# Placing the one-hot gather fills of the expert windows: two runs, or single fills between the experts' matmuls

### What does this kernel compute?

```python
def grouped_moe(x, w_router, w_gate, w_up, w_down):
    ...
    hg = jnp.einsum('bsd,edf->bsef', x, w_gate)
    hu = jnp.einsum('bsd,edf->bsef', x, w_up)
    act = jax.nn.silu(hg) * hu * gates[..., None].astype(x.dtype)
    return jnp.einsum('bsef,efd->bsd', act, w_down)

def reference(...):
    for l in range(DEPTH):
        proj = jnp.einsum('bsd,dn->bsn', x, w_in[l])
        ...                                   # three groups of heads -> mix
        x = layer_norm(DEEPNORM_ALPHA * x + mix, ln1_g[l], ln1_b[l])
        ffn = grouped_moe(x, w_router, w_gate[l], w_up[l], w_down[l])
        x = layer_norm(DEEPNORM_ALPHA * x + ffn, ln2_g[l], ln2_b[l])
    return x
```

### What does the change do?

The fills are cut and placed anew. There are 44 in place of 40: 4 for pair 0, 4 for pair 1, 4 for the gates, 16 for pairs 2 to 4 and 16 for pairs 5 to 7. Those of pair 0 stay ahead of front 0. Each other fill stands alone behind two of the four k-steps of a unit pair (a "half"): those of pair 1 in front 0, those of the gates and of pairs 2 to 4 in front 1 and the first four halves of back 0, those of pairs 5 to 7 in every second half of back 2, front 4 and back 3. From fill 4 on all go to one PSUM bank, and ScalarE does all copies.

```diff
@@ -85,17 +85,22 @@
 assert LAYER_UNITS % RING == 0
 
 
-GATHER_FILLS = {0: (0, 4), 1: (4, 20), 4: (24, 40)}
-GATE_FILLS = (20, 24)
-X_FILLS = 40
-X_BY = ["act"] * 4 + ["act", "dve"] * 8 + ["act"] * 4 + ["act", "dve"] * 8
-X_COPIES = {e: X_BY.count(e) for e in ("act", "dve")}
-assert len(X_BY) == X_FILLS
-
-
-def x_copied(n):
-
-    return X_BY[:n + 1].count(X_BY[n])
+FRONT_HALVES, BACK_HALVES = FRONT_UNITS, BACK_UNITS
+GATHERS = {0: (0, 1), 1: (1, 1), 2: (2, 3), 5: (5, 3)}
+GATHER_FILLS = {0: (0, 4), 1: (4, 8), 2: (12, 28), 5: (28, 44)}
+GATE_FILLS = (8, 12)
+X_FILLS = 44
+STEP_1 = [("front", 1, h) for h in range(FRONT_HALVES)] + [("back", 0, h) for h in range(4)]
+STEPS_3_4 = [(kind, j, 2 * h + 1) for kind, j, n in (("back", 2, 4), ("front", 4, 8), ("back", 3, 4)) for h in range(n)]
+FILL_PLACES = [("front", 0, 4 * i + 3) for i in range(4)] + STEP_1 + STEPS_3_4
+FILLS_IN = {place: 4 + n for n, place in enumerate(FILL_PLACES)}
+assert len(FILLS_IN) == len(FILL_PLACES) == X_FILLS - 4
+
+
+def gather_of(n):
+
+    j = max(j for j in GATHERS if GATHER_FILLS[j][0] <= n)
+    return j, GATHERS[j][1], n - GATHER_FILLS[j][0]
...
@@ -423,10 +426,11 @@
             s = j % 4
             return xg[s // 2][:, :, s % 2 * WIN:(s % 2 + 1) * WIN]
 
+        def x_bank(n):
+            return pb[0] if n in (1, 3) else pb[3]
+
         def wait_copied(eng, l, n):
-
-            semaphore = {"act": xw_act, "dve": xw_dve}[X_BY[n]]
-            eng.wait_ge(semaphore, l * X_COPIES[X_BY[n]] + x_copied(n))
+            eng.wait_ge(xw_act, l * X_FILLS + n + 1)
 
         def window_tokens(eng, at):
...
@@ -686,35 +690,38 @@
                 act.wait_ge(rmax_ready, l + 1)
                 act.activation(rt[:, 1], rt[:, 0], ACT.Exp).then_inc(rexp_ready, 1)
 
-                def gathered(j):
-
-                    first, end = GATHER_FILLS[j]
-                    for n in range(first, end):
-                        if X_BY[n] != "act":
-                            continue
-                        act.wait_ge(xw_filled, l * X_FILLS + n + 1)
-                        x, k = x_bank[n % 2], n - first
-                        if j == 0:
-                            act.activation(xg[0][:, 4 * k:4 * k + 4, 0:WIN], x[:, :].rearrange("p (k s) -> p k s", k=4),
-                                           ACT.Copy).then_inc(xw_act, 1)
-                        else:
-                            at = WIN if j == 1 else 0
-                            n0 = 2 * WIN - at
-                            act.activation(xg[0][:, k, at:2 * WIN], x[:, 0:n0], ACT.Copy)
-                            act.activation(xg[1][:, k, :], x[:, n0:n0 + 2 * WIN], ACT.Copy).then_inc(xw_act, 1)
-
-                def gates():
-
-                    for f in range(4):
-                        n = GATE_FILLS[0] + f
-                        act.wait_ge(xw_filled, l * X_FILLS + n + 1)
-                        act.activation(gT[:, 2 * f:2 * f + 2, :].rearrange("p j s -> p (j s)"), x_bank[n % 2][:, :],
+                def copy_fill(n):
+
+                    act.wait_ge(xw_filled, l * X_FILLS + n + 1)
+                    x = x_bank(n)
+                    if GATE_FILLS[0] <= n < GATE_FILLS[1]:
+                        f = n - GATE_FILLS[0]
+                        act.activation(gT[:, 2 * f:2 * f + 2, :].rearrange("p j s -> p (j s)"), x[:, :],
                                        ACT.Copy).then_inc(xw_act, 1)
+                        return
+                    j, pairs, k = gather_of(n)
+                    if pairs == 1:
+                        act.activation(window(j)[:, 4 * k:4 * k + 4, :], x[:, :].rearrange("p (k s) -> p k s", k=4),
+                                       ACT.Copy).then_inc(xw_act, 1)
+                    elif j == 2:
+                        act.activation(xg[1][:, k, :], x[:, 0:2 * WIN], ACT.Copy)
+                        act.activation(window(4)[:, k, :], x[:, 2 * WIN:3 * WIN], ACT.Copy).then_inc(xw_act, 1)
+                    else:
+                        act.activation(window(5)[:, k, :], x[:, 0:WIN], ACT.Copy)
+                        act.activation(xg[1][:, k, :], x[:, WIN:3 * WIN], ACT.Copy).then_inc(xw_act, 1)
+
+                def copy_fill_in(kind, j, h):
+
+                    if (kind, j, h) in FILLS_IN:
+                        copy_fill(FILLS_IN[kind, j, h])
 
                 def front(j):
 
-                    act.wait_ge(slots_free, freed(l, UNIT_AT["front", j] + FRONT_UNITS // 2 - 1))
-                    act.activation(sg, gate_bank[:, :], ACT.Exp, scale=-1.0).then_inc(gate_exp, 1)
+                    for h in range(FRONT_HALVES):
+                        if h == FRONT_HALVES // 2 - 1:
+                            act.wait_ge(slots_free, freed(l, UNIT_AT["front", j] + FRONT_UNITS // 2 - 1))
+                            act.activation(sg, gate_bank[:, :], ACT.Exp, scale=-1.0).then_inc(gate_exp, 1)
+                        copy_fill_in("front", j, h)
 
                 def turn(j):
 
@@ -724,18 +731,17 @@
                 def back(j):
 
                     for c in range(WO_CHUNKS):
+                        copy_fill_in("back", j, 2 * c)
                         act.wait_ge(slots_free, freed(l, UNIT_AT["back", j] + 2 * c + 1))
                         act.activation(yb[:, c * NW:(c + 1) * NW], y_bank[c % 2][:, :], ACT.Copy).then_inc(y_copied, 1)
-
-                gathered(0)
+                        copy_fill_in("back", j, 2 * c + 1)
+
+                for n in range(4):
+                    copy_fill(n)
                 front(0)
-                gathered(1)
-                gates()
                 for j in range(1, PAIR_COUNT):
                     turn(j - 1)
                     front(j)
-                    if j == 3:
-                        gathered(4)
                     back(j - 1)
                 turn(PAIR_COUNT - 1)
                 back(PAIR_COUNT - 1)
@@ -970,34 +976,37 @@
                 last.then_inc(counted, 1)
 
 
-                def gather(j, pairs):
-
-                    first, end = GATHER_FILLS[j]
-                    per = KT // (end - first)
-                    cols = pairs * WIN
-                    for n in range(first, end):
-                        if n >= 2 and n != GATHER_FILLS[4][0] + 1:
-                            wait_copied(pe, l, n - 2)
-                        elif n >= 2:
-                            pe.wait_ge(hT_ready, l * PAIR_COUNT + 3)
-                        for i in range(per):
-                            k = (n - first) * per + i
+                def fill(n):
+
+                    x = x_bank(n)
+                    if n >= 2:
+                        wait_copied(pe, l, n - 2 if n < 4 else n - 1)
+                    if GATE_FILLS[0] <= n < GATE_FILLS[1]:
+                        if n == GATE_FILLS[0]:
+                            pe.wait_ge(hot_ready, l * 3 + 3)
+                        for i in range(2):
+                            j = 2 * (n - GATE_FILLS[0]) + i
                             for t in range(TILES):
-                                last = mm(x_bank[n % 2][:, i * cols:(i + 1) * cols], xs[:, t, k * P:(k + 1) * P],
-                                          hot[:, t, j * WIN:j * WIN + cols], start=(t == 0), stop=(t == TILES - 1))
-                        last.then_inc(xw_filled, 1)
-
-                def gates():
-
-                    for f in range(4):
-                        n = GATE_FILLS[0] + f
-                        wait_copied(pe, l, n - 2)
-                        for i in range(2):
-                            j = 2 * f + i
-                            for t in range(TILES):
-                                last = pe.transpose(x_bank[n % 2][:, (2 * i + t) * P:(2 * i + t + 1) * P],
+                                last = pe.transpose(x[:, (2 * i + t) * P:(2 * i + t + 1) * P],
                                                     hotw[:, t, j * WIN:(j + 1) * WIN], ident)
                         last.then_inc(xw_filled, 1)
+                        return
+                    j, pairs, f = gather_of(n)
+                    cols = pairs * WIN
+                    per = 4 if pairs == 1 else 1
+                    if f == 0 and j < 2:
+                        pe.wait_ge(hot_ready, l * 3 + j + 1)
+                    for i in range(per):
+                        k = f * per + i
+                        for t in range(TILES):
+                            last = mm(x[:, i * cols:(i + 1) * cols], xs[:, t, k * P:(k + 1) * P],
+                                      hot[:, t, j * WIN:j * WIN + cols], start=(t == 0), stop=(t == TILES - 1))
+                    last.then_inc(xw_filled, 1)
+
+                def fill_in(kind, j, h):
+
+                    if (kind, j, h) in FILLS_IN:
+                        fill(FILLS_IN[kind, j, h])
 
                 def wait_unit(u):
                     pe.wait_ge(unit_in[u % RING], l * (16 * LAYER_TURNS) + 16 * (u // RING + 1))
@@ -1008,7 +1017,10 @@
                     u = UNIT_AT["front", j]
                     if j:
```

(28 more changed lines are left out.)

### What did one profiled run look like?

One profiled execution on the slowest core, in us unless ns is written; L12 is line 12 of the kernel. 1 busy time (PEld: TensorE's weight loads), 2 busy tenths in 40 slices (PEclk: granted clock), 3 DMA queues, 4 the chain that ended last, 5 costly groups with the idle time before them and its releaser, 6 DMA issues.

```text
span 2177.9 us, 19773 instructions
## 1 busy us (share of the span) xinstructions
PE 1966.8 (90%) x7100; PEld 891.4 (41%) x7101; DVE 478.2 (22%) x954; ACT 269.7 (12%) x549; POOL 34.4 (2%) x40
## 2 busy tenths in 40 slices
PE   7999999998798898888899999999969888988885
PEld 3555554444442233222254555544445323332221
DVE  2131100314411111111321311013153111211115
ACT  2111330101010010000111114201011100100001
POOL 0000002000000000000000000110000000000000
PEclk9999999998899999999999999999979999999998
DMA  8433333352679969999944333334427799699994
GB/s 338 173 122 132 116 116 136 116 194 98 244 298 421 421 276 405 421 422 420 389 165 140 131 117 116 134 128 164 154 98 309 310 421 421 259 423 421 421 421 183
DMA packets 78028, 555.07 MB, mean 255 GB/s; under 512 B 9536, under 2 KB 9920, under 8 KB 11488
## 3 DMA queue, kind: packets, MB, share of 16 engines
q1 hardware_dynamic: 74304, 538.08, 62.0%
q10 hardware_dynamic: 3136, 11.97, 1.4%
q0 software_dynamic: 480, 3.61, 0.4%
HBM read 551.53 MB, written 2.10 MB: 254 GB/s over the span
## 4 chain that ended last, share of the span: by engine, by line
issue 64%; PE 23%; DMA 10%; DVE 2%; POOL 1%; ACT 0%; SPq 0%; ACTq 0%; POOLq 0%; DVEq 0%
PE pp L814 5%; PE pp L1022 5%; PE pb L1061 4%; DMA ring<-in_w_down 4%; DMA ring<-in_w_up 4%; PE pb L986 3%; PE pp L1048 3%; PE pp L800 2%; DMA proj<-in_in_b 1%; DMA ring<-in_w_gate 1%; POOL yT L556 0%; POOL proj L560 0%; POOL yT L558 0%; POOL yT L557 0%; PE pb L788 0%
## 5 line engine op out<-in xcount | busy, mean ns | idle before, releaser
L800 PE MATMUL pp<-ring,xT 128*128 128x512 f32 (+1 forms) x1536 | 656.4, 583 | 7.9 <-DMA ring<-in_w_in 7.4
L800 PEld LDWEIGHTS pp<-ring,xT 128*128 128x128 f32 x1536 | 289.0, 191 | 328.8 <-issue 308.5
L1022 PE MATMUL pp<-ring,proj 128*64 128x512 f32 x1024 | 230.3, 596 | 46.4 <-DMA ring<-in_w_up 42.4
L1061 PE MATMUL pb<-ring,ra 128*64 128x512 f32 x1024 | 234.6, 601 | 37.3 <-DMA ring<-in_w_down 35.6
L1022 PE MATMUL pp<-ring,xT 128*64 128x512 f32 x1024 | 226.1, 594 | 22.9 <-DMA ring<-in_w_up 22.5
L814 PE MATMUL pp<-ring,yT 128*128 128x512 f32 x512 | 222.2, 596 | 9.3 <-ACT yT L661 6.7
L1022 PEld LDWEIGHTS pp<-ring,proj 128*64 128x64 f32 x1024 | 77.4, 137 | 193.6 <-issue 193.6
L1478 DVE TENSOR_TENSOR yT<-yT,pp 128x512 f32<-128x512 f32 x128 | 87.8, 687 | 298.2 <-PE pp L1048 298.2
L1061 PEld LDWEIGHTS pb<-ring,ra 128*64 128x64 f32 x1024 | 74.3, 137 | 192.2 <-issue 192.2
L814 PEld LDWEIGHTS pp<-ring,yT 128*128 128x128 f32 x512 | 97.5, 191 | 131.5 <-issue 128.4
L1022 PEld LDWEIGHTS pp<-ring,xT 128*64 128x64 f32 x1024 | 75.2, 137 | 168.1 <-issue 167.8
(11 more groups left out here) (224 smaller groups left out, 976.4 us busy)
## 6 DMA issues: line engine op xcount, KB each, us to landing
ring<-in_w_gate SPq DMA_DIRECT2D x128, 1024.0 KB, 13.4
ring<-in_w_up SPq DMA_DIRECT2D x128, 1024.0 KB, 11.5
ring<-in_w_down SPq DMA_DIRECT2D x128, 1024.0 KB, 14.9
ring<-in_w_in SPq DMA_DIRECT2D x88, 1024.0 KB, 4.8
ring<-in_w_o SPq DMA_DIRECT2D x32, 1024.0 KB, 4.8
ring<-in_w_in SPq DMA_DIRECT2D x8, 656.0 KB, 18.3
kvup<-in_w_kv_up ACTq DMA_DIRECT2D x2, 1536.0 KB, 6.2
xs<-in_x SPq DMA_DIRECT2D x2, 1024.0 KB, 8.1
```

The costliest lines, as they stand in the source:

```text
L800: last = mm(pp[2 * (c % 2) + t][:, 0:w], xT[:, k, t * P:(t + 1) * P], w_slice(slot, kk, w), start=(k == 0), stop=(k == KT - 1))
L1022: last = mm(bank[rows, :], x[:, k, rows], w_slice((u + side) % RING, kk), start=(k == 0), stop=(k == KT - 1))
L1061: last = mm(y_bank[c % 2][rows, :], hT[:, kk * P + side * SIDE:kk * P + (side + 1) * SIDE], w_slice((u + side) % RING, kk), start=(kk == 0 ...
```

### What were the times without the change?

| what | value |
| --- | --- |
| median of 3 runs | 2179.24 us (2178.28 to 2181.96) |
| profiled execution, its own time | 2180.14 us |
| its span | 2177.9 us |
| PE busy | 1966.8 us (90%) |
| DVE busy | 478.2 us (22%) |
| ACT busy | 269.7 us (12%) |
| DMA moved | 555.07 MB, mean 255 GB/s |
| issue of an expert weight unit to landing | 11.5 to 14.9 us (medians) |

### Did it help?

Change in run time: -1.2%.

The changed kernel takes 2154.82 us (median of 4 runs, 2154.11 to 2155.8) against 2179.70 us before (also of 4 runs): a ratio of 0.9881, 95% interval 0.9869 to 0.9893. So it is 25 us faster, where 54 us were forecast, and lies outside the range of 2113 to 2139 us. The execution whose profile is read here took 2154.64 us, with a span of 2152.6 us.

What follows compares the result with a forecast made beforehand. The prediction took the stream of expert weights at 421 GB/s as the bound. From 2179 us it took off 40 us for the later fills and 14 us for the first step: 2125 us, range 2113 to 2139.

Steps and rivals of the forecast that it cites:

- 54 us were forecast: Whole kernel: 40 us from the later fills and 14 us from the first step come off 2179 us, giving 2125 us.
- the forecast's 20: Ring of loaded expert weights: its eight units were taken to hold 20 us of stream.
- The limit: Expert stretches: the weight stream binds at 421 GB/s, DMA share 1.01, with TensorE busy 85.54 of 100 us.
- TensorE's 9 free us per pair: Back 2, front 4, back 3: a pair of experts takes 60 us of stream, of which TensorE needs 51.
- a loss of 40 us in both layers: Later gather run: stream lost there over both layers, expected to vanish with 16 single fills.
- 24 - 9 = 15 us: Back 2, front 4, back 3: 16 fills add about 24 us, against TensorE's 9 free us per pair.
- 14 us come back in the first step: Front 1 and back 0: the ring fills again, yet 14 us of lost stream return over both layers.
- TensorE's 77 us of work with 60 us of stream: Front 1 and back 0: front 27.8 us, its fills 21, back with combines and 4 fills 28, on 24 units.
- 8 to 9 us of loss against 16 before: First step: some 8 to 9 us of stream a layer stay lost; the first layer's run had lost 16.
- The single fill: Each fill of three windows: 20.91/16 = 1.3 us of TensorE, with perhaps 0.2 us for the switch of shape.
- The strongest rival of the forecast: Each of 40 fills costs over 0.8 us beyond 1.3, TensorE becomes the bound, about 2190 us; chance of slower 0.03.

### Why was the prediction wrong?

The main cause of the outcome: the change spreads TensorE's gather work over more weight units, so that less of it is surplus over the stream of weights; but in both steps more surplus is left than the ring of loaded units can cover, and there the stream is still lost. In the later step (back 2, front 4 and back 3) the ring covers 8 to 9 us, not the forecast's 20, and 8.5 us are lost; in the first step (front 1 and back 0) it covers only 3, and 15.5 us are lost (both in the first layer). With the new cut of the gathers alone (pair 4 in the first run, pairs 5 to 7 in the later one), in two long runs, the kernel took 2182.9 us against 2181.1 us before; with that cut and single fills in the first step only 2167.9 us, in the later step only 2168.1 us, and in both 2154.8 us. Each part brings 13 to 15 us over the two layers. Of this the first step's share is used up by the gather of pair 4, which the change moves into that step. So the gain over the kernel before appears in the later step (11.5 of 12.3 us in the first layer's expert stretch).

- The limit was read rightly. The stream of expert weights at 421 GB/s binds these stretches, long gather runs stop it, and the time falls by what is not lost: 12.3 and 11.0 us in the two expert stretches (514.6 and 513.4 us before, 502.3 and 502.4 after), 23.3 of the 25.3 us between the two spans.
- The step that failed most: TensorE's 9 free us per pair "and a ring that can run full cover" the fills of back 2, front 4 and back 3, so that a loss of 40 us in both layers vanishes. The fills beyond the free time were sized nearly right, 24 - 9 = 15 us against 16.5 measured. The ring was counted as 20 us of stream, and it gives about 9; so in place of the 40 us only 23 came back over both expert stretches. In the trace of the kernel before, TensorE stops taking weights at 773.6 us, and the stream runs on for 14.4 us, to 788.0. Then it stands still even after TensorE takes the next unit at 801.3 us, since a pair of slots is released only when its 3.5 us of matmuls are done (804.8 us) and the new load then needs time to flow (issued at 805.19 us, no bytes before 806 us):

```profile
786.00:790.00 4.00, 4.00 (x10) 1.71 (x9) 0.76 (x2) 1.22 (x4) 0.00 (x0) 1.00 0.49 205
790.00:794.00 4.00, 4.00 (x11) 1.81 (x10) 0.76 (x2) 0.69 (x3) 0.00 (x0) 1.00 0.00 0
...
798.00:802.00 4.00, 4.00 (x12) 1.48 (x12) 1.32 (x4) 0.66 (x2) 0.00 (x0) 1.00 0.00 0
802.00:806.00 4.00, 4.00 (x20) 1.29 (x18) 0.15 (x1) 0.60 (x1) 0.00 (x0) 1.00 0.00 0
806.00:810.00 4.00, 4.00 (x16) 1.25 (x12) 0.53 (x1) 0.60 (x1) 0.00 (x0) 1.00 0.89 330
```

  These windows of the kernel before end with the share of the DMA engines and their GB/s. Counted at full rate, the last row has the stream back from about 806.9 us: 14.4 us of buffer less 5.6 us of restart (3.5 to the release, 2.1 from there) is 8.8 us. By TensorE's excess it comes out alike. Before: 27.7 us of gather and 21.7 of back 2 on 8 units (19.9 us) are 29.5 us too much, and 20.0 were lost. After: 96.1 us of work (775.03 to 871.16) on 32 units (79.6 us) are 16.5 too much, and 8.5 were lost. With half the fills of pairs 5 to 7 left out the excess is 4.6 us (84.2 us of work from 775.53 to 861.62, waits taken off), nothing was lost in that stretch, and the kernel took 2141.4 us; with all of them out it took no less, 2142.8 us.
- The forecast let 14 us come back in the first step, over both layers; in the first layer nothing did (0.3 us at front 3). It compared TensorE's 77 us of work with 60 us of stream, and allowed 8 to 9 us of loss against 16 before. TensorE's work was 78.5 us (604.28 to 682.82), so that term was nearly right. But at its start the ring was already partly full, so it had less room for the stream to run on: TensorE needed 35.9 us for front 0 with the four fills of pair 1, and never waited there, where before it had waited 3 us. So only 3 us of the excess of 19 were covered and 15.5 us were lost. With pair 4's gather moved on into front 2, where TensorE had waited for weights, the step had 71.7 us of work and an excess of 12.0, again 3 were covered and 9.0 lost, and the kernel took 2145.1 us against 2154.8: the overfull step was the cause.
- The single fill was sized almost rightly. It takes 1.6 us in the beat of front 1 (3.35 us from one fill to the next, less 1.74 of matmuls), where 1.3 plus 0.2 were forecast. No fill waited for a copy by ScalarE in front 1 and back 0; the only wait for a copy there was 0.4 us, of front 1's first matmul for the last tokens of pair 1. So the one bank cost next to nothing.
- The strongest rival of the forecast (single fills so dear that TensorE becomes the limit, 2190 us) fell with these rows: 1.6 us a fill is below the 1.3 + 0.8 us that it needed.

### What carries over to other kernels?

A ring of n units is not n units of slack: take off what is under way when the consumer stops, the time until the first slot is released, and the start of the new load. Here eight units, 20 us, were worth 9, and only 3 where TensorE entered the busy step with units in hand. When filler work is spread over a stream-bound loop, sum TensorE's work and the stream's time between two moments at which TensorE waits for a weight; spreading over more units makes the loss smaller, and it ends the loss only where that sum leaves room, so the filler belongs first in the steps that wait. A change that both moves and spreads work needs a run with the move alone, or a gain in one part and a debit in another read as "no effect".

### What else the runs showed of the hardware

Faster expert stretches did not pass on in full. From the last combine of the first layer to front 0 of the second took 560.6 us before, 558.0 in the changed kernel, but 563.9 with pair 4's gather moved and 563.7 with half of the later fills left out. The work there is the same. TensorE's timeline after the changed kernel's expert stretch (it ends at 1069.66 us), and in the output projection some 400 us later:

```profile
1077.60 3.34 PE L794 MATMUL pb<-tab,xs 128*128 128x128 f32 x16 [7.95 <-DVE xs L1179]
1080.78 13.90 PE L806 MATMUL pp<-ring,xT 128*128 128x512 f32 x32
...
1467.99 27.73 PE L820 MATMUL pp<-ring,yT 128*128 128x512 f32 x64 [3.33 <-ACT yT L665]
```

The same in the kernel with pair 4's gather moved (its stretch ends at 1060.74 us):

```profile
1070.92 3.65 PE L794 MATMUL pb<-tab,xs 128*128 128x128 f32 x16 [10.17 <-issue]
1074.35 14.87 PE L806 MATMUL pp<-ring,xT 128*128 128x512 f32 x32
...
1462.70 30.76 PE L820 MATMUL pp<-ring,yT 128*128 128x512 f32 x64 [3.33 <-ACT yT L666]
```

The idle time for the norm is 10.17 us in place of 7.95, the first matmuls behind it take 1.2 us longer, and the 64 matmuls of the output projection 3.0 us longer. These are 6.5 us; later differences of both signs bring the sum to 5.9. The clock goes with the last of them. The 80 us from 400 us behind the expert stretch on, first in the changed kernel and then with pair 4's gather moved:

```profile
1469.66:1549.66 80.00, 78.69 (x190) 35.26 (x189) 14.63 (x27) 1.28 (x1) 0.00 (x0) 1.00 0.46 168
1460.74:1540.74 80.00, 76.72 (x177) 34.16 (x178) 18.24 (x27) 3.10 (x7) 0.00 (x0) 0.96 0.42 156
```

The granted clock is the third value from the right, as a share of 2.4 GHz; a mean below 1 has time at 1.2 GHz in it. 0.04 x 80 = 3.2 us is about the 3.0 us of the projection. The longer idle time ends with "issue", a wait whose cause the profile does not show; it was 10.09 us in the kernel before too. What makes the clock and this wait differ was not tested.
